# Each engine takes its own branch round the overflow path of a mixture-of-experts layer, and ScalarE copies embedding halves earlier

## The chip, the core and the metric

The kernel runs on 1 core of a Trainium2 chip, in one launch. The metric is device time in microseconds. The kernel before takes 1168.29 us, the median of 3 runs (1167.26 to 1172.17).

TensorE (PE; its weight loads are PEld), VectorE (DVE), ScalarE (ACT), GpSimd (POOL) and SyncE (SP, which only starts DMAs and waits) each run a program of their own, in order. They meet through semaphores: an instruction adds to one when it is done, another engine waits until it has reached a number.

## The reference, cut

One decoder layer is computed for 512 prompt tokens and 32 sample tokens of 1024 values each, in float32. The part that the change touches is the mixture of experts and what follows it:

```python
x = x + (sigmoid(ga) * y_a + sigmoid(gb) * y_b) @ w_out
t = rmsnorm(x, g_ffn)
# top 1 of 4 groups, top 2 of its 8 experts: combine is (tokens, 32), two nonzero values in a row
hid = silu(einsum('td,edf->tef', t, w_gate)) * einsum('td,edf->tef', t, w_up)      # d 1024, f 256
x = x + einsum('tef,te,efd->td', hid, combine, w_down)
x = x + sigmoid(rmsnorm(x, g_ple) @ w_ple_gate) * (p @ w_ple_proj)                  # the embeddings p: 256 wide
y = rmsnorm(x, g_final)
```

## The kernel before

The 544 tokens are five tiles: 0 to 3 of 128 prompt tokens, and tile 4, the short one, with the 32 sample tokens. `LAST` and `ORDER` are the order (4, 0, 1, 2, 3) of the last two stages. The program has three blocks of code for each engine, with an overflow part between the first and the last.

**First block.** The mixing layer, the output projection with the router (`out_*` functions), then the experts (`experts_*`, L903 to L1081). The router gives each expert up to 64 rows (`CAP`). DVE compares the largest count of an expert with 64 and writes the result to the one integer `flag` (L881). For each of the 32 experts, TensorE transposes the gathered rows (`turn`, L948), multiplies with the gate and up weights (`gate_up`, L963), transposes the hidden rows (L986) and multiplies with the down weights (`down`, L976). ACT computes tanh and scales the up half (L1008, L1010), DVE makes the hidden rows (`gate`, L1047 to L1055), and both copy the result out of PSUM (`rows_out`, L1018 and L1063). GpSimd gathers the rows of an expert three ahead and scatters its results to DRAM (`y_dram`, named expert_rows, L924). SyncE loads the 3 MB of weights of each expert six ahead of use, and behind the last of them the gate weights of the embeddings (L914).

**The embedding halves.** `p @ w_ple_proj` needs neither experts nor router. It is made in halves of 512 columns, `ple_half(pe, t, c)` (TensorE, L486) and `keep_half(act, t, c)` (ACT copies it out of PSUM, L502); `ple_short` and `keep_short` do the short tile. `PPN` numbers them and `PPB` names the PSUM bank of each. The first ones all use bank 7, so each waits until ACT has copied the one before. `EARLY` sets three of them beside experts 28, 29 and 30, the short one and two more follow expert 31, and the halves (2, 1), (3, 0) and (3, 1) stand at the head of the last block:

```python
EARLY = {NE - 4: (0, 0), NE - 3: (0, 1), NE - 2: (1, 0)}
```

**Between the blocks.** At the end of a block all engines drain and meet at a barrier. Then each reads `flag` into a register (L1843), and all branch (L1962) round the overflow path, a block of its own that would compute the rows beyond 64 of each expert in a loop. With these inputs no expert has more than 64 rows, and the path is not run.

**Last block** (L1962 to the end of the program). SyncE waits for all scatters (`y_out`) and loads both expert rows of each token (`load_rows`, L899 for the short tile, L901 for the others), then the final gain. For each tile i in the order `LAST`, DVE adds the two expert rows (`experts_in`, L2103 and L2104, L2109 and L2110), ACT sums squares (`norm3`, L2047 and L2049), DVE makes the root by Newton steps (`scale_of`, L444 to L452 and L2121) and copies the transposed rows (`turned`, L2129; L2168 for the short tile), TensorE transposes (`turn`, L1995; L2019 for the short tile) and multiplies with the gate weights (`gate`, L2010, two halves of 512 columns a tile; L2028 for the short one), ACT takes tanh (L2067, L2071), DVE multiplies with the embeddings (`gated`, L2138 and L2139, L2143 and L2144), ACT sums squares (`norm4`, L2056, L2058) and DVE scales to the output (`rows_done`, L2154, L2163). For the short tile, whose columns lie on four groups of partitions, TensorE adds the squares over the groups (L2023 and L2038). L2038 stands between the two gate halves of tile 0 and waits for `norm4(0, 0)`. SyncE stores each half (L1978).

## Time and profile before

| | |
|---|---|
| median of 3 runs | 1168.29 us (1167.26 to 1172.17) |
| the profiled execution | 1170.7 us |
| its span | 1169.0 us |
| mean granted clock of TensorE | 0.983 |
| TensorE busy | 1118.0 us, 96% |
| DVE busy | 614.0 us, 53% |
| POOL busy | 290.0 us, 25% |
| ACT busy | 242.8 us, 21% |
| DMA | 191.86 MB, 164 GB/s on average |

Times in the trace count from the start of the span. The experts take the span's stretch from 820 to 1082 us, the last block that from 1086 to 1169. Busy time of TensorE is that of its matmuls, whose ends are modelled. A group "x12" is 12 instructions merged; a float32 matmul of the program shows as two in the trace. The bracket at the end of a timeline row is the idle time of that engine before it, and what ended it; "issue" is nothing that the trace shows. The granted clock is TensorE's, as a share of 2.4 GHz.

### The profile page before, as it was taken

What the parts mean: (1) busy time and instruction counts of PE and PEld (TensorE: products, weight loads), DVE (VectorE), ACT (ScalarE), POOL (GpSimd) and SP (SyncE); (2) the same over time, 40 slices, a digit from 0 to 9 for tenths busy, and PEclk for the clock granted to TensorE, in tenths of its full rate; (3) what the DMA queues carried; (4) which work ended last, traced back from release to release, by engine and by line L of the source; (5) the groups of instructions that cost most, each with busy time, mean ns of one, the idle gap of its engine ahead of it and who ended that gap; (6) DMA issues with size and microseconds to landing.
All of it is one profiled execution on the core that took longest, in us unless ns stands there. A gap on an engine that the chain in (4) does not pass through costs nothing. (4 is left out here: it accounts for less than half of the span.)

```text
span 1169.0 us, 15956 instructions
## 1 busy us (share of the span) xinstructions
PE 1118.0 (96%) x6071; PEld 820.8 (70%) x6071; DVE 614.0 (53%) x1312; ACT 242.8 (21%) x453; POOL 290.0 (25%) x242
## 2 busy tenths in 40 slices
PE   9999999999999999999999999999999998899796
PEld 9888888788888877788888887456555554454442
DVE  5355778846376787545534344444234433323474
ACT  2232220104232110451111010111122211112221
POOL 2304221222322212334334432011222221221000
PEclk9999999999999899999999999999999999999899
DMA  7223211321521043522222244907699999997401
GB/s 234 72 75 111 73 37 57 115 91 36 157 65 52 21 126 122 170 73 73 96 85 72 72 168 143 379 19 266 238 387 389 381 388 390 397 396 286 177 22 54
DMA packets 97956, 191.86 MB, mean 164 GB/s; under 512 B 10758, under 2 KB 74838, under 8 KB 85720
## 3 DMA queue, kind: packets, MB, share of 16 engines
q1 hardware_dynamic: 91988, 181.47, 43.3%
q0 software_dynamic: 5440, 8.94, 2.4%
q8 instruction: 49, 0.80, 0.3%
q10 hardware_dynamic: 452, 0.42, 0.1%
q14 instruction: 27, 0.22, 0.1%
HBM read 180.43 MB, written 17.98 MB: 170 GB/s over the span
## 5 line engine op out<-in xcount | busy, mean ns | idle before, releaser
L1714 PE MATMUL ps<-arena,weights 128*128 128x272 f32 x2240 | 529.2, 395 | 2.1 <-ACT arena L1230 1.3
L1714 PEld LDWEIGHTS ps<-arena,weights 128*128 128x128 f32 x2240 | 422.8, 191 | 91.6 <-issue 4.6
L1185 POOL TENSOR_TENSOR weights<-weights 128x512 f32<-128x512 f32 x160 | 216.5, 1361 | 490.8 <-PE ps L1714 432.0
L963 PE MATMUL ps<-arena 128*64 128x256 f32 x864 | 104.3, 396 | 13.8 <-DMA arena<-in_w_up 12.8
L963 PEld LDWEIGHTS ps<-arena 128*64 128x64 f32 x864 | 62.5, 142 | 47.2 <-DMA arena<-in_w_up 14.1
L1230 ACT ACTIVATE arena<-ps 128x272 f32<-128x272 f32 x80 | 31.5, 394 | 254.6 <-DVE arena L1379 159.6
L1047 DVE TENSOR_SCALAR arena<-arena 64x256 f32<-64x256 f32 x32 | 9.1, 285 | 137.8 <-ACT arena L1008 137.8
L924 POOL DMA_INDIRECT expert_rows<-arena x32 | 29.2, 913 | 186.0 <-DVE arena L1063 181.0
L2010 PE MATMUL ps<-arena 128*128 128x512 f32 x128 | 55.8, 594 | 0.4 <-DVE arena L2129 0.4
L1729 PE MATMUL ps<-weights,arena 128*128 128x256 f32 x256 | 55.6, 379 | 0.0
L1729 PEld LDWEIGHTS ps<-weights,arena 128*128 128x128 f32 x256 | 48.7, 190 | 6.6
L1750 PE MATMUL ps<-arena 128*128 128x64 f32 (+1 forms) x448 | 51.6, 270 | 1.8 <-DVE arena L1519 1.8
L1750 PEld LDWEIGHTS ps<-arena 128*128 128x128 f32 (+1 forms) x448 | 49.8, 185 | 4.5 <-DVE arena L1519 2.7
L976 PE MATMUL ps<-arena 128*64 128x512 f32 x216 | 52.3, 605 | 0.6 <-DVE arena L1072 0.6
L1008 ACT ACTIVATE arena<-ps,arena 64x256 f32<-64x256 f32 x32 | 15.0, 468 | 150.8 <-PE ps L963 150.8
L2010 PEld LDWEIGHTS ps<-arena 128*128 128x128 f32 x128 | 24.0, 190 | 29.3 <-issue 28.7
L610 PE MATMUL ps<-weights,arena 128*128 128x512 f32 x96 | 43.5, 599 | 0.0
L1384 DVE TENSOR_TENSOR arena<-ps,arena 128x272 f32<-128x272 f32 x40 | 17.6, 440 | 48.7 <-PE ps L1714 48.7
L948 PEld LDWEIGHTS ps<-ident,arena 64*128 64x128 f32 x256 | 30.6, 200 | 15.0 <-DMA arena<-token_rows,arena 7.8
L1374 DVE TENSOR_TENSOR arena<-ps,arena 128x272 f32<-128x272 f32 x40 | 17.6, 439 | 40.5 <-PE ps L1714 29.7
L552 POOL DMA_INDIRECT arena<-token_rows,arena x32 | 30.7, 959 | 29.5 <-DVE arena L872 14.6
L1382 DVE TENSOR_TENSOR arena<-ps,arena 128x272 f32<-128x272 f32 x40 | 17.6, 441 | 38.0 <-PE ps L1714 37.8
(281 smaller groups left out, 1237.9 us busy)
## 6 DMA issues: line engine op xcount, KB each, us to landing
weights<-in_w_in SPq DMA_DIRECT2D x36, 1024.0 KB, 5.1
arena<-in_w_gate SPq DMA_DIRECT2D x27, 1024.0 KB, 22.6
arena<-in_w_up SPq DMA_DIRECT2D x27, 1024.0 KB, 28.4
arena<-in_w_down SPq DMA_DIRECT2D x26, 1024.0 KB, 29.3
weights<-in_w_gate SPq DMA_DIRECT2D x5, 1024.0 KB, 22.7
weights<-in_w_down SPq DMA_DIRECT2D x5, 1024.0 KB, 31.2
weights<-in_w_up SPq DMA_DIRECT2D x5, 1024.0 KB, 31.1
arena<-in_x_prompt SPq DMA_DIRECT2D x8, 512.0 KB, 6.6
```

The lines of the kernel that those rows point to most:

```text
L552: nc.gpsimd.indirect_dma_start(out=xg[s][0:CAP], out_offset=None, in_=x1_dram, in_offset=bass.IndirectOffsetOnAxis(ap=tb[0:CAP, e, 0:1], a ...
L610: ins = mm(ps[:, b, :], m[:, k, tok(t)], W[:, s, k, :], start=(k == 0), stop=(k == KT - 1))
L924: nc.gpsimd.indirect_dma_start(out=y_dram, out_offset=bass.IndirectOffsetOnAxis(ap=tb[0:CAP, e, 1:2], axis=0), in_=yo[s], in_offset=None, ...
L948: ins = tr(ps[:, k // 4, (k % 4) * P:(k % 4) * P + CAP], xg[s][0:CAP, k:D:KT], ident[0:CAP, 0:CAP])
L963: ins = mm(ps[u * UP:u * UP + CAP, 2 + s, 0:DE], xgT[s][:, k, :], w[e % 6][:, k, :], start=(k == 0), stop=(k == KT - 1))
L976: ins = mm(ps[c * UP:c * UP + CAP, 4 + c, :], hidT[s][:, k, :], wdn[e % 6][:, k, 512 * c:512 * c + 512], start=(k == 0), stop=(k == 1))
L1185: nc.gpsimd.tensor_tensor(SW[:, i], x, y, op).then_inc(s_ready, 1)
L1230: nc.scalar.activation(E[:, 0 if role == "P1" else 1, :], ps[:, b, 0:HF], ACT.Copy).then_inc(freed, 1)
L1714: ins = mm(ps[:, b, 0:HF], w4[:, k, :], x4[:, k, :], start=(k == 0), stop=(k == 3))
L1729: ins = mm(ps[0:TOK[t], b, 256 * u:256 * u + 256], hT[:, k, tok(t)], wv[u][:, k, :], start=(k == 0), stop=(k == KT - 1))
L1750: ins = mm(ps[0:r, b, 64 * c:64 * c + 64], Kl[:, h, c * P:c * P + r], Ql[:, h, 64 * c:64 * c + 64], start=True, stop=True)
L2010: ins = mm(ps[:, b, :], h3T[i % 2][:, k, :], wpg[c][:, k, :], start=(k == 0), stop=(k == KT - 1))
```

## The change

The change takes the barrier, the block boundary and the common branch out. Each engine waits for the flag at the head of its expert loop and reads it into a register there; behind the loop it branches by itself round its own part of the overflow path, which is now a function (`more_sync`, `more_gpsimd`, `more_tensor`, `more_scalar`, `more_vector`) with a few waits ahead of it that the barrier gave before. The last block becomes functions (`rows_sync` and so on) that follow in the same block.

In the expert loop ACT copies an early half ahead of the next expert's gate. The halves (2, 1), (3, 0) and (3, 1) follow directly on the ones before, on TensorE and ACT, so that ACT's `norm3(0)` comes behind all of them. SyncE loads the rows of the short tile and tile 0, then of tile 1, then the final gain, then tiles 2 and 3; the gain came last before. DVE's order at the head of the last stage changes, and the last tile is weighted by the gain before its root is known, and then scaled half by DVE, half by ACT.

```diff
@@ route @@
-            link(v.tensor_scalar(flag, rf[0:1, 15:16], float(CAP), None, ALU.is_gt))
+            v.tensor_scalar(flag, rf[0:1, 15:16], float(CAP), None, ALU.is_gt).then_inc(scales_ready, 1)
@@ experts_sync @@
+            sp.wait_ge(scales_ready, 3)
+            over = sp.value_load(flag, min_val=0, max_val=1)
             for e in range(NE - 6):
...
+            for s in range(2):
+                sp.wait_ge(y_out[s], 16 * (NE // 2))
+            with sp.If(over > 0):
+                more_sync(sp)
+            for t in (NT - 1, 0):
+                load_rows(sp, t)
@@ experts_pool @@
             keep_slots(ORDER[NT - 1])
+            pool.wait_ge(scales_ready, 3)
+            over = pool.value_load(flag, min_val=0, max_val=1)
...
             pool.wait_ge(rec_out, 16 * 2 * NT)
+            with pool.If(over > 0):
+                more_gpsimd(pool)
@@ experts_tensor @@
             turn(1)
+            pe.wait_ge(scales_ready, 3)
+            over = pe.value_load(flag, min_val=0, max_val=1)
             for e in range(NE):
...
+            with pe.If(over > 0):
+                more_tensor(pe)
             ple_short(pe)
-            for t, c in ((1, 1), (2, 0)):
+            for t, c in ((1, 1), (2, 0), (2, 1), (3, 0), (3, 1)):
                 ple_half(pe, t, c)
@@ experts_scalar @@
             gate(0)
+            act.wait_ge(scales_ready, 3)
+            over = act.value_load(flag, min_val=0, max_val=1)
             for e in range(NE):
+                if e in EARLY:
+                    keep_half(act, *EARLY[e])
                 if e + 1 < NE:
                     gate(e + 1)
                 rows_out(e)
-                if e in EARLY:
-                    keep_half(act, *EARLY[e])
+            with act.If(over > 0):
+                more_scalar(act)
             keep_short(act)
             for t, c in ((1, 1), (2, 0)):
+                keep_half(act, t, c)
+            for t, c in ((2, 1), (3, 0), (3, 1)):
                 keep_half(act, t, c)
@@ experts_vector @@
             gate(0)
+            dve.wait_ge(scales_ready, 3)
+            over = dve.value_load(flag, min_val=0, max_val=1)
...
+            with dve.If(over > 0):
+                more_vector(dve)
@@ more_sync: one of the five; the other four differ likewise @@
+            sp.wait_ge(rec_out, 16 * 2 * NT)
+            sp.wait_ge(gu_ready, NE)
+            sp.wait_ge(dn_ready, NE)
             blocks(0)
@@ between the blocks @@
-        over = nc.values_load(flag, min_val=0, max_val=1)
...
-        with nc.If(over > 0):
-            with nc.Block() as block:
...
-        with nc.Block() as block:
@@ rows_sync @@
-                for s in range(2):
-                    sp.wait_ge(y_out[s], 16 * (NE // 2))
-                for t in LAST:
-                    load_rows(sp, t)
+            load_rows(sp, 1)
...
             sp.dma_start(gfin, a["g_final"].unsqueeze(0).to_broadcast([P, D])).then_inc(gf_loaded, 16)
+            load_rows(sp, 2)
+            load_rows(sp, 3)
...
                 for s in range(2):
-                        sp.wait_ge(out_ready, upto(i, s))
+                    if (i, s) == (NT - 1, 1):
+                        sp.wait_ge(last_scaled, 1)
+                    else:
+                        sp.wait_ge(out_ready, upto(i, s))
@@ rows_tensor @@
-                ple_half(pe, 2, 1)
-                ple_half(pe, 3, 0)
-                ple_half(pe, 3, 1)
@@ rows_scalar @@
-                keep_half(act, 2, 1)
                 norm3(0)
-                keep_half(act, 3, 0)
-                keep_half(act, 3, 1)
                 norm3(1)
...
+            t = LAST[NT - 1]
+            act.wait_ge(last_rows, 3)
+            nc.scalar.activation(out3[t % 2][:, half(1)], out3[t % 2][:, half(1)], ACT.Copy, scale=rs[:, t:t + 1]).then_inc(last_scaled, 1)
@@ rows_vector @@
+            def weighted(i, s):
+                t = LAST[i]
+                if s == 0:
+                    dve.wait_ge(y_stored[t % 2], 32)
+                dve.wait_ge(x3_ready, upto(i, s))
+                v.tensor_tensor(out3[t % 2][:, half(s)], x1[:, t, half(s)], gfin[:, half(s)], ALU.mult).then_inc(last_rows, 1)
+            def last_done(i):
...
+                rstd(v, link, ss[:, t:t + 1], r)
+                v.engine_nop().then_inc(last_rows, 1)
+                dve.wait_ge(last_rows, 1)
+                v.tensor_scalar(out3[t % 2][:, half(0)], out3[t % 2][:, half(0)], r, None, ALU.mult).then_inc(out_ready, 1)
...
                 experts_in(1)
-                scale_of(0)
                 turned(1)
+                scale_of(0)
                 scale_of(1)
-                gated(0, 0)
                 experts_in(2)
+                gated(0, 0)
                 for i in range(1, NT):
...
+                if i == NT - 1:
+                    weighted(i, 0)
                     gated(i, 1)
-                    rows_done(i)
+                if i == NT - 1:
+                    weighted(i, 1)
+                    last_done(i)
+                else:
+                    rows_done(i)
```

On TensorE, behind the down matmuls of expert 31 (L976 before, L988 now), the program went over the block's end, the register load and the branch before its last three embedding halves (L486, two matmuls a half):

```order
L976 MATMUL ps<-arena 64x512 x4
L495 MATMUL ps<-weights,arena 32x256 x8
L486 MATMUL ps<-weights,arena 128x512 x4
L1083 UNCONDITIONAL_BRANCH
L1843 TENSOR_LOAD arena
L1962 COMPARE_AND_BRANCH
...
L1983 UNCONDITIONAL_BRANCH
L486 MATMUL ps<-weights,arena 128x512 x6
L2019 MATMUL ps<-ident,arena 128x128 x2
```

```order
L988 MATMUL ps<-arena 64x512 x4
L1012 COMPARE_AND_BRANCH
...
L1012 UNCONDITIONAL_BRANCH
L495 MATMUL ps<-weights,arena 32x256 x8
L486 MATMUL ps<-weights,arena 128x512 x10
L1278 MATMUL ps<-ident,arena 128x128 x2
```

The branch now stands ahead of the short embedding product, and all five halves behind it are one run.

The register load of TensorE is now at the head of the expert loop, between the transposes of expert 1 and those of expert 0's hidden rows:

```order
L975 MATMUL ps<-arena 64x256 x16
L960 MATMUL ps<-ident,arena 128x64 x8
L996 TENSOR_LOAD arena
L996 ISA x2
L1000 MATMUL ps<-ident,arena 128x64 x2
L975 MATMUL ps<-arena 64x256 x16
```

It brings two small operations of the sequencer with it, as on every engine.

On DVE, behind the sums of tile 0's expert rows (L2109 and L2110, now L1366 and L1367) in the last stage; of each root (L444 to L452) its first row stands here. Before:

```order
L2110 TENSOR_TENSOR arena<-arena 128x512
L444 TENSOR_SCALAR sum_sq<-ps 128x1
...
L2121 TENSOR_SCALAR half_rstd<-rstd 128x1
L2129 TENSOR_TENSOR arena<-ps,gain_cols 128x512 x2
L444 TENSOR_SCALAR sum_sq<-sum_sq 128x1
...
L2138 SCALAR_TENSOR_TENSOR arena<-arena,weights 128x256
L2139 SCALAR_TENSOR_TENSOR arena<-arena 128x256
L2109 TENSOR_TENSOR arena<-arena 128x512
```

And now:

```order
L1367 TENSOR_TENSOR arena<-arena 128x512
L1386 TENSOR_TENSOR arena<-ps,gain_cols 128x512 x2
L444 TENSOR_SCALAR sum_sq<-ps 128x1
...
L1378 TENSOR_SCALAR half_rstd<-rstd 128x1
L444 TENSOR_SCALAR sum_sq<-sum_sq 128x1
...
L1366 TENSOR_TENSOR arena<-arena 128x512
L1367 TENSOR_TENSOR arena<-arena 128x512
L1395 SCALAR_TENSOR_TENSOR arena<-arena,weights 128x256
L1396 SCALAR_TENSOR_TENSOR arena<-arena 128x256
```

The copy of the transposed rows went ahead of the first root, and the short tile's `gated(0, 0)` (L2138, now L1395) behind the sums of tile 1.

## Rows read from the trace of the kernel before

**Rows 1.** The chain of waits, 1040 us on: start us, us, what
```profile
1098.21 0.08 DVE sum_sq L444
...
1100.02 0.15 DVE half_rstd L2121
...
1108.95 13.84 PE ps L2010 x32
...
1158.96 0.70 ACT arena L2071
```

**Rows 2.** Stretches: us; busy PE, PEld, DVE, ACT, POOL; PEclk; DMA share; GB/s
```profile
1000.00:1040.00 40.00, 34.02 (x230) 18.98 (x228) 14.01 (x30) 7.64 (x15) 7.48 (x8) 0.96 1.02 393
...
1081.50:1086.60 5.10, 0.04 (x1) 0.00 (x0) 0.00 (x0) 0.60 (x1) 0.00 (x0) 0.89 0.00 0
1086.60:1094.70 8.10, 8.04 (x12) 3.43 (x13) 0.85 (x2) 1.70 (x4) 0.00 (x0) 0.65 0.73 249
1094.70:1100.00 5.30, 4.81 (x75) 3.50 (x74) 4.53 (x13) 1.75 (x3) 0.00 (x0) 1.00 1.03 414
```

**Rows 3.** Instructions of L1083, the block's end: durations in ns min/median/max, start us
```profile
L1083 PEldq DRAIN  x1: 4673/4673/4673, 1076.9 to 1076.9; - x1
...
L1083 POOLq DRAIN  x1: 7071/7071/7071, 1078.4 to 1078.4; - x1
```

**Rows 4.** The same for L1843, the register load, and L1962, the branch
```profile
L1843 PEldq TENSOR_LOAD <-arena x1: 489/489/489, 1085.8 to 1085.8; - x1
L1843 SPq FUSED_REGOPS  x1: 186/186/186, 1086.2 to 1086.2; - x1
...
L1962 PEldq COMPARE_BRANCH  x1: 223/223/223, 1086.4 to 1086.4; - x1
```

**Rows 5.** Timeline, embedding halves: start us, us, engine line op [idle before <-releaser]
```profile
1055.94 0.60 ACT L502 ACTIVATE arena<-ps 128x512 f32<-128x512 f32 x1
...
1056.59 1.98 PE L486 MATMUL ps<-weights,arena 128*128 128x512 f32 x4 [0.92 <-ACT arena L502]
...
1077.84 3.70 PE L486 MATMUL ps<-weights,arena 128*128 128x512 f32 x8
1086.66 8.22 PE L486 MATMUL ps<-weights,arena 128*128 128x512 f32 x12 [5.12 <-PEq L1083]
```

**Rows 6.** DMA issues at 1025.5, 1030.6, 1075.4, 1078.5, 1088.6: us to landing last
```profile
arena<-in_w_up SPq DMA_DIRECT2D x1, 1024.0 KB, 31.9
...
arena<-in_w_up SPq DMA_DIRECT2D x1, 1024.0 KB, 34.6
...
expert_rows<-arena POOLq DMA_INDIRECT x1, 5.3
...
expert_rows<-arena POOLq DMA_INDIRECT x1, 3.6
...
arena<-expert_rows SPq DMA_DIRECT2D x1, 1024.0 KB, 5.1
```

**Rows 7.** Timeline of TensorE at the head of the experts
```profile
828.97 0.45 PE L986 MATMUL ps<-ident,arena 64*128 64x64 f32 x2 [2.00 <-DVE arena L1055]
```

**Rows 8.** Timeline of the last block
```profile
1086.82 1.76 SPq L899 DMA_DIRECT2D arena<-expert_rows  x4
...
1090.33 0.43 DVE L2103 TENSOR_TENSOR arena<-arena 128x256 f32<-128x256 f32 x1 [12.02 <-DMA arena<-expert_rows]
...
1095.71 3.66 PE L2028 MATMUL ps<-arena 128*32 128x256 f32 x64 [0.49 <-DVE arena L2168]
...
1100.82 7.13 PE L2010 MATMUL ps<-arena 128*128 128x512 f32 x16 [0.43 <-DVE arena L2129]
...
1103.24 0.43 DVE L2138 SCALAR_TENSOR_TENSOR arena<-arena,weights 128x256 f32<-128x256 f32 x1
...
1104.48 0.19 ACT L2056 ACTIVATION_READ_ACCUMULATOR arena<-arena 128x1 f32 x1
...
1163.97 1.41 DVE L2163 SCALAR_TENSOR_TENSOR arena<-arena,rstd 128x512 f32<-128x512 f32 x2
```

More of the change, by code:

```diff
@@ new lines, in layer @@
+        x2_ready, r3_ready, scale_ready, h3t_ready, h3t_copied = (sem(n) for n in (
+            "x2_ready", "squares3_ready", "scale3_ready", "x2t_ready", "x2t_copied"))
+        pg_ready, tanh3, x3_ready, r4_ready, out_ready = (sem(n) for n in (
+            "ple_gate_ready", "tanh3_done", "x3_ready", "rstd4_ready", "out_ready"))
+        y_stored = [sem(f"y_stored{i}") for i in range(2)]
+        last_rows, last_scaled = sem("last_rows_ready"), sem("last_half_scaled")
+        sums4_ready = sem("short_sums_ready")
@@ L1163, in _ @@
                 experts_sync(sp)
+                rows_sync(sp)
             @block.gpsimd
@@ L1329, in _ @@
                 experts_scalar(act)
+                rows_scalar(act)
             @block.vector
```

580 lines of the change are left out of this document (288 added, 292 removed).

## The prediction, as put on record before the result

> **What bounds the kernel now.** I read the chain of waits first, since it says which work sets the end: from 1086.66 us on it is a run of TensorE pieces with a few short DVE pieces between them, and after the last matmul, at 1158.96, ten us of ACT, DVE and one store [rows 1]. So whatever brings the first matmul of the last block forward brings the end forward, if nothing in between becomes late. The table of stretches comes second, for what lies ahead of that run: from 1081.5 to 1086.6 TensorE works 0.04 us, and in the 8.1 us after it the granted clock is 0.65, then 1.00 again [rows 2]. It also shows that the experts are bound by their weights nearly to their end: from 1000 to 1040 the DMA share is 1.02, and TensorE is busy 34 of 40 us. Third, the instructions of the block's end explain the hole: TensorE's drain ended at 1081.6 (1076.9 + 4.67), but GpSimd's, from 1078.4 on, took 7.07 us, to 1085.5 [rows 3]. Only then come the register load on every engine (0.49 us on TensorE) and the branch (0.22), which fill the time up to 1086.66 [rows 4].
>
> **The change, part by part.** All times are on the clock of the profiled execution.
>
> *Early halves.* At expert 29 TensorE waits before its embedding half (L486) for ACT's copy of the half before: ACT first does the next gate and the expert's rows and copies at 1055.94, to 1056.54; TensorE starts at 1056.59 after 0.92 us of idle [rows 5]. Expert 30's piece shows the same again, and none at expert 28, whose half needs no copy. With the copy ahead of the gate, ACT does it some 6 us earlier, in its idle time; the gate's input comes 3 us behind the half's, so it isn't held up. Is the time then given back to the weights? The up weights of expert 30 were issued at 1025.52 and landed after 31.9 us, at 1057.4 [rows 6]; that expert's gate and up matmuls began at 1058.50 and would now want 1057.6. Those of expert 31 landed at 1030.64 + 34.6 = 1065.2 and are wanted near 1066.4. Both are just in time, so both waits count: **-1.84 us**. The other end is 0, if the margin of 0.2 us is gone.
>
> *The barrier.* TensorE's halves now follow each other, so the 5.12 us ahead of them go [rows 5]. The 12 matmuls of the last three halves took 8.22 us, begun at the lower of the two clock levels (1.2 GHz, 0.5 in the rows) and ended at the upper (2.4 GHz). At the upper one such matmuls take 0.43 (13.84 us for 32 [rows 1]), 12 of them 5.2. That is **-5.1 and -3.0 us**: TensorE is through the halves at 1081.54 - 1.84 + 5.2 = 1084.9, where it was 1094.88.
>
> *Register loads and branches.* The loads move to the head of the expert loop. Each costs 0.49 us on TensorE, and two small operations follow, of which SyncE's longer one shows 0.19: 0.7 in all [rows 4]. TensorE idles 2.00 us there, to 828.97, waiting for DVE [rows 7], so 0. DVE loads behind its first gate, and what stands behind the load there, the copy for the first down matmuls, has over 5 us until TensorE asks for it; ACT, GpSimd and SyncE idle at that place. Behind SyncE's wait is queued the load of expert 6, which waits for TensorE's first gate anyhow. If TensorE's load could begin only when its array runs dry, it would still fit the 2.00; were it to follow DVE's release, it would cost 0.7. I take 0, since it stands ahead of that wait. The branch on TensorE (0.22) is issued while the down matmuls of expert 31 run: 0.
>
> *Rows.* SyncE now waits for the last scatter alone. That was issued at 1078.47 and landed after 3.6 us, at 1082.1; the one before took 5.3 [rows 6]. Now issued at 1076.6, it lands between 1080.2 and 1081.9: say 1081.1. From the first row load (1086.82) to DVE's first sum (1090.33) were 3.5 us, and the two sums take 0.9 [rows 8]: short rows at 1085.5, 0.6 later than TensorE wants them. ACT squares them (0.5), which it did before between the halves, in time; now the sum of squares comes at 1086.1, so the short gate (L2028) starts at 1086.4, 1.5 us behind the halves, where it was 0.8: **+0.7**. It takes 3.66, to 1090.0. The rows of tile 0, issued 1.8 us behind the first load, land after 5.1 [rows 6], at 1088.0, and DVE has summed them by 1090.8 (2.7 us: 1095.48 to 1098.21 [rows 1]); the last four transposes wait for that. DVE's copy of the transposes begins at 1090.8, and 0.7 later, at 1091.5, the gates of tile 0 begin; they began at 1100.82 [rows 8], so 9.3 earlier, as the sum so far says.
>
> *DVE's new order.* From 1090.8 on DVE has the copies (1.3), two scales of 2.0 each (1098.21 to 1100.17 [rows 1]), the sums of tile 1 (2.7), and only then `gated(0, 0)` (0.9), and ACT squares behind it (0.5, to 1104.67 before [rows 8]): ready at 1100.4. TensorE is through gate (7.13) and transposes (0.9) at 1099.5, and its small sum matmul (L2038, now L1297) waits for these squares, with `gate(1, 1)` queued behind it. Before, they were there four us ahead. **+0.9**: that gate starts at 1100.5 where it was 1108.95. From there TensorE runs without a hole for 50.0 us to the last tanh [rows 1]. Of the rows, tile 2's sums end near 1110 and are wanted near 1114, so nothing else gets in.
>
> *The end.* DVE's two scalings, 1.41 us [rows 8], become one on DVE and one on ACT, at the same time. ACT's copy of a half took 0.60 [rows 5]; with the nop ahead of it both are done near 1164.7 instead of 1165.38. Of these 0.7 the second store loses some behind the first on SyncE: **-0.5**. Of the two new weightings on DVE (0.7 each) one falls into idle of 5 us, the other beside ACT's squares of the last half: 0, with 0.1 to spare.
>
> Sum: -1.84 - 5.1 - 3.0 + 0.7 + 0.9 - 0.5 = -8.9 us. The profiled execution took 1170.7 (span 1169.0), 2.4 above the median of the runs; it becomes 1161.8, and the median of 1168.29 becomes **1159.4**. Bounds: without any new wait and with all of the 0.7 at the end -10.7 (1157.6); with the early halves worth nothing, the scatter at its late end (+0.8) and a register load in the way (+0.7), -5.6 (1162.7).
>
> **The rivals.** A measurement of this kernel tells 0.5% (5.8 us) from no change, so faster means below 1162.4.
>
> 1. *The early halves give nothing*, since the weights of experts 30 and 31 are what TensorE then waits for. For it: margins of 0.2 and 1.2 us in a stretch bound by DMA. Against it: the landings themselves. -7.1: 1161.2.
>
> 2. *A taken branch stalls.* TensorE's branch ended at 1086.6 and its first matmul began at 1086.66 [rows 4, 5], though it jumped over the same code. That code now lies elsewhere in each stream, so a stall may come where none was. Its price by the nearest small transfers: four row loads were used 3.5 us after the first issue, of which 1.8 was issuing, so about 2. On TensorE the down matmuls hide most of that; on SyncE, which branches while all wait for rows, nothing: 1161.4. The Trainium skill (Runtime: NRT & Kernel Launch, "Instruction fetch mechanics") says that a taken branch whose target isn't in the fetched window forces a fetch of it before execution goes on. By that rule the time is this rival's if the targets lie outside; the rows of the old branch show none.
>
> 3. *The rows are late.* GpSimd's drain lasted to 1085.5, and it may be the scatter that it waited for. Then SyncE passes at 1076.6 + 7.1 = 1083.7, the short rows come at 1088.1, and TensorE idles 3.2 us instead of 0.6: 1162.0. If the clock falls too, as it did in the hole, another 3.0: 1165.0. Against it: the DMA engines moved nothing from 1081.5 to 1086.6 [rows 2].
>
> 4. *Slower: the clock stays low.* TensorE now meets several waits in a row. In the hole its clock fell, and was back within 8 us of work. If it fell while TensorE waits for rows and stayed at 1.2 GHz over the gates, a gate of 6.9 us would take 13.8. That decides from 9 us of such matmuls on, which eat the whole gain; over four gates it is +27.7, with late rows +2.6: 1189.7. Against it: waits of 0.49 and 0.43 us [rows 8] left the clock at 1.00, and it came back under a run of matmuls like this one.
>
> **How the numbers follow.** Forecast 0.64 (its own range is 1157.6 to 1162.7, all but the edge faster), rival 1 0.12, rival 2 0.09, rival 3 0.12, rival 4 0.03. Faster: the forecast with 0.10, 0.08 and 0.03 of the first three rivals, 0.85. Same: what these leave, 0.02 + 0.01 + 0.09 = 0.12. Slower: 0.03. The range runs from 1156.5, the lower bound less about 1 us of spread between runs, to 1164.0; it leaves out the late rows with a fallen clock and rival 4.
>
> **What would show it.** TensorE's L486 matmuls without a hole and at clock 1.00; no idle before them at experts 29 and 30, and the gate matmuls of 30 and 31 not released by DMA; SyncE's first row load within a few tenths of the scatter's landing; about 1 us of wait before the small sum matmul, and TensorE's 2.00 us at the head of the experts unchanged. The forecast is wrong if TensorE waits over 2 us for rows, if a register load ends its idle near 828, or if the last gates take more than their 50 us.

## The result, and the profile after

The changed kernel took 1165.77 us (median of 20 runs, 1160.53 to 1168.45) where the kernel before, measured beside it, took 1170.61 (20 runs, 1167.01 to 1176.06): ratio 0.995, 95% interval 0.9936 to 0.9964, so 4.8 us less instead of the 8.9 forecast. The same file, measured three more times, gave 0.9944, 0.9935 and 0.9935 (below), that is 6.6, 7.6 and 7.6 us. The profiled execution took 1166.92 (span 1165.2) where that of before had 1170.7 (1169.0).

TensorE's waits from 1050 to 1170, first in the changed kernel (us in total, times, longest):

```profile
PE ps L1297 <- ACT arena L1314: 0.7, 1, 0.7
PE ps L988 <- DVE arena L1096: 0.6, 1, 0.6
PE ps L1278 <- DVE arena L1361: 0.5, 1, 0.5
```

then in the kernel before:

```profile
PE ps L486 <- PEq L1083: 5.1, 1, 5.1
PE ps L486 <- ACT arena L502: 1.8, 2, 0.9
```

The hole of 5.1 and the two waits of 0.9 for ACT's copies are gone. New are 0.7 for the samples' squares (L1297, forecast 0.9) and 0.5 for the row sums (L1278). The stretches of the changed kernel that answer to [rows 2] (columns as there):

```profile
1082.00:1090.80 8.80, 8.80 (x24) 3.71 (x20) 0.83 (x3) 2.77 (x5) 0.90 (x1) 1.00 0.36 77
1090.80:1092.40 1.60, 0.88 (x8) 0.54 (x8) 0.87 (x3) 0.99 (x3) 0.00 (x0) 1.00 0.94 366
1092.40:1097.40 5.00, 4.84 (x72) 3.18 (x72) 3.30 (x5) 0.56 (x1) 0.00 (x0) 1.00 1.05 394
```

All five halves run at a granted clock of 1.00 (2.4 GHz). The timeline of the changed kernel, for [rows 5, 7, 8]: TensorE at the head of the experts, an embedding half at expert 29, the late halves; the last row loads and the first sum of rows; the samples' gate, tile 0's, and the small sum matmul; the end.

```profile
832.92 0.45 PE L1000 MATMUL ps<-ident,arena 64*128 64x64 f32 x2 [2.00 <-DVE arena L1077]
...
1061.73 1.98 PE L486 MATMUL ps<-weights,arena 128*128 128x512 f32 x4
...
1081.99 8.85 PE L486 MATMUL ps<-weights,arena 128*128 128x512 f32 x20
...
1086.85 1.76 SPq L899 DMA_DIRECT2D arena<-expert_rows  x4
...
1090.40 0.43 DVE L1360 TENSOR_TENSOR arena<-arena 128x256 f32<-128x256 f32 x1 [7.94 <-DMA arena<-expert_rows]
...
1091.34 0.44 PE L1278 MATMUL ps<-ident,arena 128*128 128x128 f32 x2 [0.50 <-DVE arena L1361]
...
1097.41 7.13 PE L1272 MATMUL ps<-arena 128*128 128x512 f32 x16
...
1106.13 0.38 PE L1297 MATMUL ps<-sum_sq_halves,weights 128*128 128x1 f32 x2 [0.68 <-ACT arena L1314]
...
1161.65 0.72 ACT L1345 ACTIVATE arena<-arena,rstd 128x512 f32<-128x512 f32 x1 [2.23 <-DVEq L1437]
```

The 2.00 us ahead of the first hidden transposes (830.92 to 832.92) are the same 2.00 as before [rows 7]. TensorE's register load (line 996, 828.4 to 829.3) doesn't even need them: it ran on the sequencer while the array was still busy with matmuls issued before it, to 830.92. SyncE's load and its branch, and TensorE's branch:

```profile
L905 SPq TENSOR_LOAD <-arena x1: 469/469/469, 820.5 to 820.5; - x1
L905 SPq FUSED_REGOPS  x1: 191/191/191, 821.0 to 821.0; - x1
...
L919 SPq COMPARE_BRANCH  x1: 58/58/58, 1086.7 to 1086.7; - x1
...
L1012 PEldq COMPARE_BRANCH  x1: 235/235/235, 1079.1 to 1079.1; - x1
```

SyncE's row load is issued 0.15 us behind the start of its branch: no stall.

For a comparison by parts, take five instants that the timelines of all kernels have: the hidden transposes of expert 28 (h28) and of expert 31 (h31), the samples' gate, tile 0's gate and the second small sum. In us, each part from one instant to the next; "before 2" and "after 4" are profiles taken in one later measurement (below):

| part | before | after | before 2 | after 4 |
|---|---|---|---|---|
| start of expert 0 (first gate matmul) | 822.27 | 826.23 | 820.22 | 823.05 |
| expert 0 to h28 | 224.15 | 226.33 | 223.81 | 223.97 |
| h28 to h31 | 27.46 | 25.47 | 27.46 | 25.47 |
| h31 to samples' gate | 21.83 | 14.36 | 22.07 | 15.96 |
| samples' gate to tile 0's gate | 5.12 | 5.03 | 5.12 | 6.72 |
| tile 0's gate to small sum | 7.84 | 8.71 | 7.84 | 8.49 |
| small sum to last tanh | 50.29 | 50.40 | 50.29 | 50.40 |
| last tanh to end | 10.03 | 8.67 | 10.01 | 8.65 |
| h28 to end, in sum | 122.58 | 112.63 | 122.79 | 115.68 |

So in the first profile the part that the change touches is 9.95 us shorter, and the kernel as a whole 3.8: 4.0 us were lost ahead of expert 0 and 2.2 among the experts, where the program is the same but for five register loads. Is that loss the change's, or the execution's? And is 9.95 what an execution normally gains? The experiments ask these two.

### The profile page after: what moved, and what is told of

It is laid out like the page before. It is cut to its first block, busy times and chain, and to the rows that moved or that the text cites. A ratio compares the mean times of both kernels' runs of the same rounds, so it can differ in the third digit from the quotient of the medians.

```text
span 1165.2 us, 15953 instructions
## 1 busy us (share of the span) xinstructions
PE 1124.4 (97%) x6071; PEld 823.7 (71%) x6071; DVE 612.8 (53%) x1313; ACT 243.7 (21%) x454; POOL 288.2 (25%) x242
## 4 chain that ended last, share of the span: by engine, by line
PE 52%; DMA 11%; DVE 4%; issue 2%; POOL 0%; SPq 0%; ACT 0%; POOLq 0%; DVEq 0%; ACTq 0%
PE ps L2105 28%; DMA arena<-in_w_up 6%; PE ps L975 5%; DMA arena<-token_rows,arena 4%; PE ps L1272 4%; PE ps L988 3%; PE ps L610 3%; PE ps L2141 2%; PE ps L960 2%; PE ps L621 1%; DMA weights<-in_w_out 1%; PE ps L2213 1%; PE ps L632 1%; PE ps L656 1%; PE ps L486 0%
## 5 line engine op out<-in xcount | busy, mean ns | idle before, releaser
L975 PE MATMUL ps<-arena 128*64 128x256 f32 x864 | 110.0, 412 | 14.0 <-DMA arena<-in_w_up 13.1
L975 PEld LDWEIGHTS ps<-arena 128*64 128x64 f32 x864 | 65.0, 148 | 50.5 <-DMA arena<-in_w_up 14.0
L988 PE MATMUL ps<-arena 128*64 128x512 f32 x216 | 52.3, 604 | 0.6 <-DVE arena L1096 0.6
```

What stands on the lines that cost most here:

```text
L975: ins = mm(ps[u * UP:u * UP + CAP, 2 + s, 0:DE], xgT[s][:, k, :], w[e % 6][:, k, :], start=(k == 0), stop=(k == KT - 1))
L988: ins = mm(ps[c * UP:c * UP + CAP, 4 + c, :], hidT[s][:, k, :], wdn[e % 6][:, k, 512 * c:512 * c + 512], start=(k == 0), stop=(k == 1))
```

## Experiments

Each ratio is against the kernel before, measured beside the variant, with its 95% interval; "tail" is the time from h28 to the end in the profiled execution.

### Both kernels again

No edit. The kernel before, as a control:

> The kernel before, unchanged. The two profiles so far differ by 3.96 us at the gate matmuls of expert 0 (822.27 and 826.23), which lies ahead of all that the change touches, while from the hidden transposes of expert 28 to the end they took 122.6 and 112.6 us. Theory A (the luck of the clock): the stretches in which TensorE is granted half clock fall at other places in each execution, for either kernel; then this profile starts expert 0 anywhere from 819 to 828, and the ratio of the times is 1.000. Theory B (the change costs time upstream, by its register loads or by where its code lies): every execution of the kernel before starts expert 0 within 1 us of 822.3. Under both the last 122.6 us are 122 to 124.

1169.28 us, ratio 1.0001 (0.998 to 1.0022), tail 121.30, expert 0 at 820.60.

> The kernel before. Theory A: expert 0 anywhere from 820 to 826, from expert 28's hidden transposes to the end 120.5 to 122.6 us, by whether the clock is low for 3.4 or 6.8 us behind the hole. Rival B: expert 0 at 822 or earlier. Ratio 1.000, within 0.002.

1169.62 us, ratio 1.0007 (0.999 to 1.0025), tail 122.79, expert 0 at 820.22. Both tails are of one kernel; they differ in the part behind the hole (20.57 and 22.07 us from h31 to the samples' gate), where the clock is low for 3.4 us in the one and for 6.8 in the other, which the first profile of before has too.

The changed kernel, three times:

> The changed kernel, unchanged. Theory A: expert 0 starts anywhere from 819 to 828, the stretch from the hidden transposes of expert 28 to the end is again 112 to 113 us, and the low clock stretches before 400 us lie elsewhere than at 168 and 182. Theory B: expert 0 starts within 1 us of 826.2 and the low clock shows at 168 and 182 again. Ratio to the kernel before 0.994 to 0.997 under both.

1163.10 us, ratio 0.9944 (0.9924 to 0.9964), tail 115.87, expert 0 at 826.07.

> The changed kernel once more, with its profile. Theory A (its executions differ by what the clock loses ahead of the experts and by when the last rows arrive; the tail is about 8 us shorter than before's in each): from expert 28's hidden transposes to the end 112.5 to 116 us, where before has 121 to 123; ratio 0.9935 to 0.9955. Rival B (the start of the experts is later by some 4 us in the changed kernel itself): expert 0's gate multiplies start near 826 again, whatever low-clock stretches lie ahead.

1163.18 us, ratio 0.9935 (0.9913 to 0.9957), tail 114.19, expert 0 at 826.38.

> The changed kernel. Theory A (start of the experts drawn afresh in each execution by the clock's low stretches ahead of it): expert 0 anywhere from 820 to 827; from the last scatter's issue to the first row load 4.2 to 5.9 us, and the short gate 5.5 us behind that load; ratio to before 0.9935 to 0.995. Rival B (loads of the registers cost 3 to 4 us): expert 0 at 825 or later.

1162.49 us, ratio 0.9935 (0.9912 to 0.9958), tail 115.68, expert 0 at 823.05. The first profile of the changed kernel turns out to be its best tail: the four have a mean of 114.6, the three of before 122.2, a gain of 7.6 us and not 9.95. In this one TensorE's waits from 1050 to 1170 are

```profile
PE ps L1278 <- DVE arena L1361: 2.1, 1, 2.1
PE ps L988 <- DVE arena L1096: 0.6, 1, 0.6
PE ps L1297 <- ACT arena L1314: 0.5, 1, 0.5
```

and its stretches from the end of the halves on

```profile
1085.40:1088.40 3.00, 0.82 (x4) 0.50 (x4) 1.27 (x3) 1.05 (x3) 0.00 (x0) 1.00 0.91 256
1088.40:1095.20 6.80, 6.41 (x73) 4.20 (x73) 3.46 (x6) 1.15 (x2) 0.00 (x0) 0.75 1.03 388
```

TensorE waits 2.1 us for the samples' rows, works 0.82 of 3.0 us, and in the 6.8 us behind it the granted clock is 0.75: the samples' gate takes 5.35 instead of 3.66. That is rival 3 of the prediction, at a smaller size.

### The early half by itself

```diff
 for e in range(NE):
+    if e in EARLY:
+        keep_half(act, *EARLY[e])
     if e + 1 < NE:
         gate(e + 1)
     rows_out(e)
-    if e in EARLY:
-        keep_half(act, *EARLY[e])
```

> The kernel before with ACT's early halves ahead of the next gate, and nothing else. Theory of the prediction: TensorE's idle of 0.92 us before L486 at experts 29 and 30 is gone, no DMA wait takes its place, the stretch from the hidden transposes of expert 28 to the block's end shrinks by 1.8 to 2.0 us, and so does the time: ratio 0.998. Rival: the weights of experts 30 and 31 land too late, TensorE's gate matmuls of 30 or 31 are released by a DMA, and the stretch shrinks by under 1 us.

1170.3 us, ratio 0.9993 (0.997 to 1.0016). h28 to h31 is 25.47, the 2 us are gained, and h31 to the samples' gate 22.05; tail 120.80. Its difference from the two tails above with the same 6.8 us of low clock behind the hole is 1.8 to 2.0. The total shows 0.8 of them, within the interval. The last scatter landed 4.6 us before the first row load was issued, so behind the barrier a somewhat later landing costs nothing.

### The change without the early half

The same edit backwards, in the changed kernel.

> The changed kernel with ACT's early halves behind the expert's rows, as before. Theory of the prediction: 1.8 to 2.0 us slower than the changed kernel over the stretch from the hidden transposes of expert 28 to the end (114.5), so ratio to the kernel before 0.996 to 0.998. Rival: the scatter and the rows bound what follows, and the stretch is within 0.5 us of the changed kernel's 112.6.

1162.4 us, ratio 0.9933 (0.9914 to 0.9953), against 1163.10 with it: no difference beyond the intervals. h28 to h31 27.46, h31 to the samples' gate 14.21, tail 114.23, against 112.63 to 115.87 (mean 114.6) with the early halves. They give their 2 us on TensorE, and in three of the four profiles something takes them back. What differs is the last scatter. DMA issues of the two last scatters (us to landing), here

```profile
expert_rows<-arena POOLq DMA_INDIRECT x1, 4.5
...
expert_rows<-arena POOLq DMA_INDIRECT x1, 2.9
```

and in the fourth profile of the changed kernel

```profile
expert_rows<-arena POOLq DMA_INDIRECT x1, 5.3
...
expert_rows<-arena POOLq DMA_INDIRECT x1, 5.6
```

Issued 2 us earlier against expert 28, the last scatter lands 2.6 us later behind its issue. The same 5.6 stands in the second and third profile of the changed kernel, 4.0 in the first. In flight at that time is the second load of the embedding gate's weights: the two loads (2048 KB each) took 27.2 us in the median to land in the first profile.

### The second load of the gate's weights, cut

The kernel leaves out seven eighths of this 2 MB load, so that most of half the gate's weights are missing.

```diff
+n = 1 if c else KT
-sp.dma_start(wpg[c], ...[:, 512 * c:...].rearrange(...))
+sp.dma_start(wpg[c][:, 0:n, :], ...[0:n * P, 512 * c:...].rearrange(...))
```

> The changed kernel with the second load of the embedding gate's weights cut to its first eighth (a wrong product in half of the gate's columns: this run leaves out seven eighths of 2 MB of weights, 0.9 MB... of that one load; nothing else). Theory (the last scatter lands late because the engines of that load are still busy with it up to about 1085, so an earlier issue of the scatter does not make its rows arrive earlier): from the last scatter's issue to SyncE's first row load 3.2 us or less instead of 4.2 to 5.9, the short gate's start no later than 2.5 us behind the end of the halves, time 1 to 3 us less than the changed kernel: ratio to before 0.990 to 0.993. Rival (the landing is the scatter's own time, whatever else is in flight): 4 to 6 us from issue to the first row load as in the changed kernel, ratio 0.994 to 0.996.

1161.09 us, ratio 0.9908 (0.9882 to 0.9934). The same again, measured beside the fourth profile of the changed kernel:

> The changed kernel with the second load of the embedding gate's weights cut to its first eighth. Theory: scatter to first row load 3.2 us, short gate 1.39 us behind the last half, from expert 28's hidden transposes to the end 112.2 us again; median 0.5 to 2 us under the changed kernel's of the same call. Rival (in other executions the landing takes 4 us or more with the cut load too): a lag of 4 to 6 us, tail 113 to 116 us, no difference of the medians.

1160.81 us, ratio 0.9936 (0.9915 to 0.9958). In both the last two scatters land as here:

```profile
expert_rows<-arena POOLq DMA_INDIRECT x1, 2.6
...
expert_rows<-arena POOLq DMA_INDIRECT x1, 2.9
```

TensorE then no longer waits for DVE ahead of the samples' transposes, only ACT's squares come late:

```profile
1075.55 8.85 PE L486 MATMUL ps<-weights,arena 128*128 128x512 f32 x20
1084.24 0.38 PE L1279 MATMUL ps<-ident,arena 128*128 128x128 f32 x2
1085.48 0.38 PE L1283 MATMUL ps<-sum_sq,weights 128*128 128x1 f32 x2 [0.86 <-ACT arena L1306]
1085.79 3.66 PE L1288 MATMUL ps<-arena 128*32 128x256 f32 x64
```

The tails are 112.22 and 112.21 us. The fourth corner is the cut load without the early halves:

> The changed kernel with the second load of the embedding gate's weights cut to its first eighth (half of the gate's columns get a wrong product; seven eighths of one 2 MB load are left out) and with the early embedding halves on ScalarE where before has them. Theory (the cut acts only by letting an early scatter land): the scatter is issued 2 us later against expert 28 than in the cut kernel with early halves and lands in the same 3.2 us; from expert 28's hidden transposes to the end 114.2 us, as in the uncut kernel without early halves and 2.0 us more than the cut kernel with them. Rival (the cut alone speeds the end): 113 us or less.

1165.18 us, ratio 0.9953 (0.9936 to 0.997); scatter 2.9, tail 114.23, exactly that of the uncut kernel without the early halves. (Its median is above the uncut kernel's 1162.4, but its profiled execution took 1160.40: the runs vary ahead of the tail.) So with the load out of the way the early halves are worth 2.0 us (114.23 to 112.21), and without them the cut leaves the tail as it was (114.23). Of the ratios, 0.9953 without and 0.9936 with the halves differ by 2.0 us; their intervals overlap.

With the load in place it depends on when the load ends. In all 18 profiles the last scatter is issued 4.60 us behind h31. The landings in us behind h31; the last column names the variants below by their edit:

| | load lands | scatter lands | tail | profiles |
|---|---|---|---|---|
| barrier, no early half | 7.6 to 7.7 | 8.2 to 8.3 | 121.3 to 122.8 | the three of before |
| barrier, no early half | 5.7 to 5.8 | 7.5 | 120.5, 123.0 | register loads alone; halves ahead of the barrier |
| barrier, early half | 7.8 | 8.4 | 120.8 | early half by itself |
| changed, no early half | 5.7 | 7.5 | 114.2 | one |
| changed, early half | 7.9 to 8.3 | 8.6 to 9.0 | 112.5 to 113.1 | the first; small orders (3); end not split |
| changed, early half | 10.3 to 10.4 | 10.2 | 114.2 to 115.9 | the second, third and fourth |
| load cut, early half | 3.2 to 3.3 | 7.5 | 112.2 | two |
| load cut, no early half | 1.0 | 7.5 | 114.2 | one |

Where the load is down by 5.8, the scatter lands 2.9 us behind its issue; where the load ends between 7.6 and 8.3, it lands 0.63 or 0.64 us behind the load in all nine profiles; where the load ends at 10.3, 0.18 ahead of it. The load ends about 2 us later against h31 with the early halves, since TensorE is 2 us further and the load isn't. It ends another 2 us later in the six profiles (the three of before, three of the changed kernel) in which the transposes of experts 27 and 28 are 7.4 to 9.8 us apart; in the other twelve TensorE waited longer there, and they are 11.1 to 11.7 apart. What sets that rhythm among the experts, the runs don't show. The two loads of the gate's weights in the first and, below it, in the fourth profile of the changed kernel; the second has the later start and the shorter landing:

```profile
L916 SPq DMA_DIRECT2D arena<-in_w_ple_gate x2: 2647/5724/8800, 1048.0 to 1061.5; - x2
DMA to landing us min/median/max: 24.5/27.2/29.9
```

```profile
L916 SPq DMA_DIRECT2D arena<-in_w_ple_gate x2: 2444/6522/10599, 1043.8 to 1055.9; - x2
DMA to landing us min/median/max: 26.9/28.7/30.4
```

It ends at 1086.0 and 1082.8, the last scatter lands at 1086.6 and 1082.7.

So the early halves are worth 1.2 to 1.7 of their 2 us in the one rhythm (112.5 to 113.1 against 114.23) and between nothing and -1.6 in the other (114.2 to 115.9; an estimate, since the kernel without them was profiled in the first rhythm only. With the scatter at 8.3 us the rows would be in time for its 14.21).

### The halves early, the barrier kept

```diff
 ple_short(pe)
-for t, c in ((1, 1), (2, 0)):
+for t, c in ((1, 1), (2, 0), (2, 1), (3, 0), (3, 1)):
     ple_half(pe, t, c)
```

and the same on ACT, with the three halves of the last block dropped there.

> The kernel before, barrier kept, but all five of the late embedding halves (1,1), (2,0), (2,1), (3,0), (3,1) run ahead of the block's end on TensorE and ScalarE, none behind it. Theory (the hole is the wait for GpSimd's drain, which ends as the last scatter lands, and 5.1 us of it and up to 3 us of low clock behind it are recovered by work ahead of the barrier): the halves end near 1089 instead of 1094.9 with the clock full through them; then TensorE idles until the scatter has landed, the rows of the samples have been loaded (2 us) and summed; the short gate starts 3.5 to 5 us later than in the changed kernel, at about 1096 to 1097, so the total is that of the kernel before: ratio 0.998 to 1.002. Rival (what the changed kernel gains is only the clock): the short gate starts no later than in the changed kernel and the ratio is 0.994 to 0.996.

1172.17 us, ratio 1.0005 (0.9988 to 1.0023), tail 122.96. Its halves end at 1089.14, 13 us behind h31 as in the changed kernel, at full clock; but ACT is the last through the barrier, the row loads are issued at 1091.12, and the next matmul is

```profile
1095.53 0.69 PE L2016 MATMUL ps<-ident,arena 128*128 128x128 f32 x2 [6.39 <-DVE arena L2098]
```

TensorE waited 6.39 us, and the granted clock is 0.73 and 0.80 in the stretches behind the halves:

```profile
1089.20:1096.80 7.60, 1.12 (x4) 0.79 (x5) 1.27 (x3) 1.08 (x3) 0.00 (x0) 0.73 0.47 139
1096.80:1103.60 6.80, 5.96 (x72) 3.53 (x72) 4.95 (x15) 1.62 (x3) 0.00 (x0) 0.80 1.02 416
```

Work moved ahead of the barrier only moves the hole behind it. What the change gains by the barrier is the earlier row loads.

The instructions of the block's end show one more thing, here and in the kernel before:

```profile
L1083 POOLq DRAIN  x1: 7072/7072/7072, 1080.9 to 1080.9; - x1
```

GpSimd's drain takes 7.07 us, though the scatter under it lands in 2.9 here and took 3.6 in [rows 6]. Six profiles with that barrier have 7.071 or 7.072, though the landing varies from 2.9 to 3.8 us. In these the scatter isn't what sets its length. It is no fixed length either: the changed kernel has the same drain behind its last scatter, though no row load waits for it there. In the fourth profile, where the scatter landed after 5.56 us, it is

```profile
L1471 POOLq DRAIN  x1: 8677/8677/8677, 1077.0 to 1077.0; - x1
```

and with landings of 4.1 to 4.4 us it takes 7.22 to 7.49, with 5.6 it takes 8.68 to 8.72: each of these seven ends 3.08 us behind the landing. So the drain does wait for the scatter, as rival 3 took it to, but in the kernel before 7.07 us is its least length, and that bound.

### The register loads alone

```diff
-link(v.tensor_scalar(flag, ...))
+v.tensor_scalar(flag, ...).then_inc(scales_ready, 1)
 ...
+pe.wait_ge(scales_ready, 3)
+pe.value_load(flag, min_val=0, max_val=1)
 for e in range(NE):
```

and the two lines on the other four engines at the places of the changed kernel, in the kernel before.

> The kernel before, with only the five loads of the overflow flag into a register at the head of the expert loop (as in the changed kernel) and the one-link shorter chain behind the flag; the block boundaries and the order of work at the end are those before, and the values loaded are not used. Theory A (the loads are hidden; the 4 us by which the profiled execution of the changed kernel reached expert 0's first gate multiply late are TensorE clock lost upstream, which differs from execution to execution): ratio 1.000, within 0.998 to 1.002; from expert 0's first multiply to expert 28's hidden transposes 224 to 226.5 us. Rival B (the loads or their waits delay the experts): ratio 1.0025 to 1.004, about 3 to 4 us slower, and a start of expert 0 some 4 us later than in the kernel before, beyond what low-clock stretches ahead of it explain.

1170.79 us, ratio 0.9988 (0.9966 to 1.0011), expert 0 at 824.78, and from there to h28 223.78. The kernel with the barrier kept and no such load, measured beside it, has expert 0 at 824.81, with its four stretches of low clock ahead of it at the same places. The rival (3 to 4 us) falls. The tail is 120.53, 1.0 of it less than before's at the very end (9.00 instead of 10.03 behind the last tanh); counted with the three of before it gives a mean of 121.8 and the change a gain of 7.2 us instead of 7.6. The five profiles without the loads start expert 0 between 820.22 and 824.81, mean 821.9; the thirteen with them between 819.99 and 826.38, mean 823.3. What goes with a late start is the clock: ahead of expert 0 it is at 1.2 GHz for 17 us or more in the eight profiles that start behind 823, one of them without the loads, and for 6.8 to 17.1 us in the other ten. From 150 to 200 us the fourth profile of the changed kernel and, below it, the second of before have

```profile
150.00:200.00 50.00, 48.62 (x293) 42.06 (x292) 37.04 (x71) 8.98 (x16) 11.68 (x8) 0.90 0.12 41
```

```profile
150.00:200.00 50.00, 49.28 (x313) 42.23 (x312) 38.47 (x77) 10.72 (x25) 10.57 (x8) 0.97 0.14 44
```

and 0.90 stands there in the barrier-kept kernel too, 0.97 in the fastest start of all, 819.99, which has the loads. A mean difference of 1.3 us between groups that spread by 2 is not told apart from nothing.

### Small orders of the last block

The samples' squares between the last two copies on ACT, where the kernel before had them among its halves:

```diff
-for t, c in ((2, 1), (3, 0), (3, 1)):
-    keep_half(act, t, c)
 ...
+keep_half(act, 2, 1)
+keep_half(act, 3, 0)
 norm3(0)
+keep_half(act, 3, 1)
```

> The changed kernel with the samples' squares moved on ScalarE to between the copies (3,0) and (3,1), as they were placed among the halves before. Theory (0.7 to 0.9 us between the row sums and the short gate's tail in the changed kernel comes from copies queued ahead of the squares): the wait for the samples' scale ahead of the fourth sum falls from 8.5-8.7 to 7.8-8.0 us from tile 0's gate, time 0.3 to 0.7 us less than the changed kernel, which this measurement cannot tell from nothing. Rival (it is VectorE's order alone, with the scale ahead of which tile 0's turned rows are copied): no change of that stretch, 8.5 to 8.7 us. Where the sums of the rows come late, the squares would hold copy (3,1) up: then the last half ends up to 1 us later on ScalarE, off TensorE's path.

1162.45 us, ratio 0.9924 (0.9899 to 0.9948), tail 112.57; tile 0's gate to the small sum 8.58, so the theory's fall to 7.8 did not come.

Tile 1's rows behind the samples' gated rows on DVE:

```diff
 turned(1)
 scale_of(0)
 scale_of(1)
-experts_in(2)
 gated(0, 0)
+experts_in(2)
```

> The changed kernel with one step moved on VectorE: tile 1's rows are added (experts_in(2)) behind the samples' gated rows instead of ahead of them. Theory (the fourth sum's wait for norm4 of the samples, 0.9 us longer than before, comes from the rows of tile 1 being added ahead of the samples' gated rows): from tile 0's first gate multiply to the samples' second sum 7.8 to 8.0 us instead of 8.5 to 8.7; time 0.3 to 0.9 us less than the changed kernel. Rival (it comes from the samples' norm being late on ScalarE): unchanged 8.5 to 8.7 us.

1163.51 us, ratio 0.9935 (0.9912 to 0.9958), and 8.56. The wait has moved, not gone:

```profile
1101.19 0.60 PE L1257 MATMUL ps<-ident,arena 128*128 128x128 f32 x4
1102.28 0.66 PE L1257 MATMUL ps<-ident,arena 128*128 128x128 f32 x4 [0.49 <-DVE arena L1367]
1102.77 0.28 PE L1297 MATMUL ps<-sum_sq_halves,weights 128*128 128x1 f32 x2
```

Before the small sum no wait for the squares is left, and now the second half of tile 1's transposes waits for the rows that were put back. DVE has no gap from 0.7 us ahead of tile 0's gate to here; either order ends with the same work. From DVE's first sum of the rows to the small sum are 15.6 to 15.9 us in the profiles in which the rows bind and the clock stays at 1.00: 15.73 in the first after, 15.60 in the third, 15.57 here.

Both moves at once:

> The changed kernel with both moves at once: the samples' squares between the copies (3,0) and (3,1) on ScalarE, and tile 1's rows added behind the samples' gated rows on VectorE. Theory: the stretch from the samples' gate to tile 0's gate 5.0 us as in the changed kernel, from there to the samples' second sum 7.8 us: 0.8 us less than the changed kernel; ratio to before 0.992 to 0.9945. Rival: one of the two gives all there is, and the sum is no better than the better of them.

1162.35 us, ratio 0.9934 (0.9914 to 0.9954), tail 113.06, 8.69: the theory's 7.8 fails again, for the same reason.

The five profiles whose rows come late at full clock (the first of the changed kernel, these three variants and the next) have tails of 112.5 to 113.1 us.

### The end not split

```diff
-if i == NT - 1:
-    weighted(i, 0)
 gated(i, 1)
-if i == NT - 1:
-    weighted(i, 1)
-    last_done(i)
-else:
-    rows_done(i)
+rows_done(i)
```

> The changed kernel with its last tile finished as before (both halves scaled on VectorE behind all of its squares; ScalarE's scaling of the second half and the early product with the final gain gone). Theory (the split is worth 1.36 us in the profiled execution, 0.5 forecast, part of it only a faster landing of the last store): last tanh to the end 9.1 to 10.1 us instead of 8.66; time 0.4 to 1.4 us over the changed kernel. Rival (it is all landing time, which varies by execution): last tanh to the end within 0.2 us of 8.66 or anywhere above, with the store's issue not later.

1161.37 us, ratio 0.9933 (0.9908 to 0.9958); last tanh to end 8.90 instead of 8.66. From the last tanh to the end of the last scaling are 6.42 us here and in the kernel before, 5.85 in the changed kernel: the split is worth 0.57 in work, and 0.24 at the end. The rest of the 1.36 is the last store's way out: behind the last scaling 3.6 us passed in five profiles with the old end and 2.5 and 2.6 in two others (this one and the kernel with the loads alone).

## Why the prediction was off

**The barrier and the clock** (forecast -5.1 and -3.0, less 0.7 for the samples' rows: -7.4). Right. From h31 to the samples' gate the kernels without the early half took 14.21 us twice, those before 21.83, 20.57 and 22.07: -6.4 to -7.9. The clock term is not one number, since behind the hole the clock was low for 6.8 us in some executions and for 3.4 in one.

**The early halves and the rows' landing** (-1.84). This is the step that failed. "No idle at experts 29 and 30, gates not released by DMA" came true, h28 to h31 -1.99, and 20 us on some of the time (0.3 to 0.8 us in five profiles) or all of it (three profiles) was lost again, by the step *Rows*: "issued at 1076.6, it lands between 1080.2 and 1081.9", that is in 3.6 to 5.3 us wherever it is issued. I took the landing for the scatter's own. The runs show 2.9 when the weights' second load is down in time or is cut, 3.6 to 4.4 when that load ends 7.6 to 8.3 us behind h31 (0.64 behind the load), and 5.6 when it ends at 10.3. The samples' gate starts either 1.39 us behind the halves or 5.5 us behind the first row load, whichever is later: in the four profiles of the changed kernel by the row load, from 0.15 (the first, where the forecast for this step came true: 1.54 us behind the halves, forecast 1.5) to 1.9 us late, and twice with a lower clock behind it (another 1.7). The forecast without this term is -7.1, where the tail measured -7.6 in the mean. That is near the time of rival 1 (1161.2, chance 0.12), though its mechanism, experts bound by their weights, did not come. What came is rival 3's late rows, at 0.15 to 3.6 us with the clock in place of its 2.6 or 5.6, and behind a load, not behind GpSimd's drain: SyncE's first row load stands 0.27 us behind the landing in all profiles of the changed kernel and its variants. My argument against rival 3, that no DMA moved between 1081.5 and 1086.6, was about the time after the load had ended; the scatter now lies before.

**DVE's order** (+0.9, measured +0.65 to +0.87). The size was right and the cause half right: it isn't where `gated(0, 0)` stands. From the copies that release tile 0's gate on, DVE has the same work in either order, roots, sums and gated rows, and TensorE waits at one place or the other.

**Loads and branches** (0). Right on TensorE, whose 2.00 us stayed. No branch stalled; rival 2 falls. The rule of the Trainium skill (Runtime: NRT & Kernel Launch, "Instruction fetch mechanics") that a target outside the fetched window makes a taken branch wait for its fetch shows no case here: the 0.15 us on SyncE leave no room for one, and whether any target lay outside, no run shows. **The end** (-0.5, measured -0.57 in work, -0.24 in time, and -1.36 between these profiles by the last store's landing). **Rival 4** did not come: the last gates took 50.4 us.

**The total.** The forecast 1159.4 and the 1165.77 measured are 6.4 us apart. Of these, 2.3 are the base: 1168.29 was the median of 3 runs, and 20 runs of the kernel before gave 1170.61. Another 1.3 are the tail, -7.6 in the mean where the sum has -8.9. The remaining 2.8 lie in this first measurement, -4.8 us in total; the three others give -6.6, -7.6 and -7.6. Single runs of the changed kernel go from 1158 to 1168 us, and the start of its experts varies with the clock ahead of them, which no term of the sum touches and for which its range left 1 us. In these profiles the start was later on average with the loads by 1.3 us, and whether any of that is the change's stays open. The tail's -7.6 mixes the two rhythms as well: all three profiles of before are in the one in which the load ends late, and against them the three of the changed kernel in that rhythm gain 7.0.

**A better version?** Seven variants of the changed kernel lie between 1160.8 and 1165.2 us, with intervals that overlap those of its last three measurements. The fastest leaves out weights that are needed. The simplest form of the gain is the changed kernel without the early half: what the early half adds depends on the rhythm, and the totals don't show it.

## What to carry to other kernels

Here the barrier cost what it kept from being issued: look for the transfer that stands behind a barrier, and not only for the engine that idles at it. A small transfer's landing time belongs to its moment, so when a step is moved forward, read what is in flight at the new time; the time gained on the engine may only be waited out at the transfer. And before a profile's difference is explained, take a second profile of each kernel: here the first two differ by 10 us in the part that changed and the mean by 7.6.

## What had not been expected of the hardware

GpSimd's drain behind an indirect DMA took 7.07 us where the scatter landed within 4.0, and ended 3.08 us behind the landing where that took longer. The load of one register from SBUF took 0.46 to 0.55 us over the five engines, with 0.19 more for the operation behind it on SyncE, and 0.28 to 0.32 when the same value was read a second time (the kernel with the loads alone). An indirect scatter's landing went from 2.9 to 5.6 us when a 2 MB load was still finishing, although the DMA share of that stretch was small: in the fourth profile of the changed kernel, from the scatter's issue on,

```profile
1077.09:1079.00 1.91, 1.91 (x6) 0.85 (x5) 0.00 (x0) 0.53 (x1) 0.90 (x1) 1.00 0.37 106
1079.00:1081.00 2.00, 2.00 (x6) 0.91 (x5) 0.00 (x0) 0.67 (x2) 0.00 (x0) 1.00 0.12 36
1081.00:1083.00 2.00, 2.00 (x7) 0.80 (x6) 0.00 (x0) 0.60 (x1) 0.00 (x0) 1.00 0.04 17
```

A mean share of 0.04 over 16 engines is no sign that a transfer will be quick. The packets in the trace show why. From 1079.4 to 1081.27 all that moves of the load are 2 KB packets of 0.08 us, one behind the other without a gap, as on a single engine. The scatter's other packets are through by 1079.4; its last four, 4 KB and 0.16 us each, begin at 1081.27, 1081.50, 1081.74 and 1081.98, each as a packet of the load ends, and between them one packet of the load each. They take turns, so they share that one engine. In the first profile the same last four follow each other from 1085.50 on, where the load has just ended.
